# A decoder layer with a 32-expert MoE: SyncE stores the normalised tokens ahead of a ring load instead of behind it

## Chip, cores and metric

The kernel runs on 1 core of a Trainium2 chip. The time is device microseconds (us) of one launch, the median of several runs. Three runs of the kernel before gave 1505.03, 1505.16 and 1508.83 us, median 1505.16.

## What is computed

One layer of a hybrid decoder, 512 tokens of width 1024, all in float32. The part that matters here comes after the mixer (SSD heads and windowed attention), whose result is the residual h:

```
h = x + concat[SSD(u), SWA(u)] @ w_out
u = rmsnorm(h, norm_ffn_g)                       # the normalised tokens
logits = u @ w_router + b_router
top_val, top_idx = top_k(logits, 4);  gate = softmax(top_val)
for e in range(32):                              # at most 128 tokens per block
    hid = clamped_swiglu(u[tokens of e] @ w1[e] + b1[e])
    h[tokens of e] += gate * (hid @ w2[e] + b2[e])
y = rmsnorm(h, norm_final_g)
```

## The kernel before

All weights come as one stream of chunks, each 128 partitions x 2048 floats (1 MB), into a ring of 12 slots in SBUF. Each chunk is split in two for the products: ScalarE rounds it (`w_hi`, line 586), and VectorE subtracts (`w_lo`, line 595, `low_of`), which counts `lo_done` up and so frees the ring slot. TensorE multiplies high by high, high by low and low by high (lines 1027, 1028 and 1033) and counts `chunk_used` up. There are three pairs of `w_hi`/`w_lo` buffers.

SyncE (SP) issues every load of the stream, in a hand-written order, each behind a wait for the count that frees its slot. Each engine runs its own program in order; a wait holds up all that is behind it on that engine.

Before the MoE loop lies the router stage. VectorE makes the normalised tokens `u2[t]`, a tile of 128 tokens each, in two pairs (`tokens(0, 2)` and `tokens(2, TT)`, line 452, count `u_made`). SP stores each tile to the DRAM tensor `u_dram` (line 1266, `u_stored`). When all four stores have landed, GpSimd gathers the tokens of expert 0 and of expert 1 from `u_dram` into `xe` (line 662), each of them also behind its list of slots (`slot_info`, line 838). TensorE transposes `xe` (line 1064); ScalarE and VectorE split it into `xe_hi` (line 719) and `xe_lo` (line 843); then the products of expert 0 begin.

VectorE's program from the second pair of tokens on is, in order: position lists, slot lists of experts 0 and 1 with the low parts of the gates and of b2 and the adding of the b2 terms to h (`constants`, line 907, count `acc_made`) between them, the low part of the third chunk of expert 0 (`low_of(..., LEAD + 3, ...)`), the low parts of b1 (lines 911 and 913), the selector for expert 0 (line 827), then `xe_lo`. The first half of w1 of expert 0 is chunks 0 to 3 of the loop; `EARLY` is 3, so the first three are split in the router stage.

SP's program in the same stretch is, in order: the last loads of the prologue, `second_load(0)` and `second_load(1)` (chunks of the second round into slots 0 and 1, line 601), four loads of b1 (line 1262), `second_load(2)`, which waits for `lo_done` to count the third chunk's low part, the four stores of the tokens, each behind `u_made`, and then `moe_sync`. That function waits for the first two token stores (they share memory with slot 11), loads slot 11 (line 606), stores the four tiles of h to `acc_dram` behind `acc_made` (line 614), waits for these stores and loads slots 9 and 10 (line 606), and goes on with `second_load(3)` and so on. From there on each load waits for the count of its slot (lines 601 and 626).

The last line of the MoE work is the scatter of each expert's output into `acc_dram` (line 671), and a final stage normalises and stores y.

Of the kernel before, what the change touches and what calls it, by code (L numbers as in the profile page):

```python
# [116 lines left out]
def build(nc, stream, x, w_dt, vectors, consts, rel_bias, norm_ffn_g, norm_final_g, w_router,  # L117
          b1, b2, out):
    _, where = shape_constants()


# [20 lines left out]
    off = SMALL  # L142
    main_w = sum(where[n][1] for n in MAIN_CONSTS)
    vec_w = sum(w for _, w in VECTORS)
    main = at("main", [P, main_w], F32, off); off += (4 * main_w + 31) // 32 * 32
    vec = at("vec", [P, vec_w], F32, off); off += (4 * vec_w + 31) // 32 * 32
# [162 lines left out]
    with ExitStack() as ctx:  # L309
# [259 lines left out]
        EARLY = 3  # L569
# [29 lines left out]
        def second_load(sp, m):  # L599
            sp.wait_ge(lo_done, LEAD + m + 1)  # L600
            sp.dma_start(ring[EXPERT_SLOT[m]][:, :], stream[N_PRO + PER_EXPERT + m, :, :]
                         ).then_inc(w_loaded[EXPERT_SLOT[m]], 16)

        def moe_sync(sp):
            def first_load(m):
                sp.dma_start(ring[EXPERT_SLOT[m]][:, :], stream[N_PRO + m, :, :]
                             ).then_inc(w_loaded[EXPERT_SLOT[m]], 16)

            sp.wait_ge(u_stored[0], 32)
            first_load(SLOTS - 1)  # L610

            for t in range(TT):
                sp.wait_ge(acc_made, t + 1)
                sp.dma_start(acc_dram[t * P:(t + 1) * P, :], h[:, t, :]).then_inc(acc_stored[t // 2], 16)
            for i in range(2):
                sp.wait_ge(acc_stored[i], 32)
                first_load(LOW_SLOTS + i)
            for m in range(EARLY, PER_EXPERT):
                second_load(sp, m)

            def rounds(first, base):
                with sp.Fori(first, E) as r:
                    for m in range(PER_EXPERT):
                        slot = EXPERT_SLOT[m]
                        sp.wait_ge(lo_done, (r + base) * PER_EXPERT + (LEAD - PER_EXPERT + m + 1))
                        sp.dma_start(ring[slot][:, :], stream[bass.ds(r * PER_EXPERT + (N_PRO + m), 1),
                                                              :, :]
                                     .rearrange("o p c -> (o p) c")).then_inc(w_loaded[slot], 16)

            rounds(2, 0)  # L630
            sp.wait_ge(count_made, 1)
            most = sp.value_load(n_max_u[0:1, 0:1], min_val=0, max_val=T)
            with sp.If(most > P):
                with sp.Fori(1, TT) as b:
                    with sp.If(most > b * P):
                        rounds(0, b * E)

            sp.wait_ge(moe_over, 1)
            for t in range(TT):
                sp.dma_start(fin[t][:, :], acc_dram[t * P:(t + 1) * P, :]).then_inc(acc_loaded, 16)  # L640
                if t == 0:
                    sp.dma_start(fin_g[:, :], norm_final_g.partition_broadcast(P)
                                 ).then_inc(acc_loaded, 16)
            for t in range(TT):
                sp.wait_ge(fin_made, t + 1)
                sp.dma_start(out[t * P:(t + 1) * P, :], fin[t][:, :]).then_inc(out_stored, 16)
            sp.wait_ge(out_stored, 16 * TT)
# [162 lines left out]
        def moe_dve(dve):  # L810
# [3 lines left out]
            def low(j, g):  # L814
                slot, _, parts = chunk_slot(j)
                low_of(dve, slot, g * PER_EXPERT + (IT + j + 1), parts)
# [370 lines left out]
        def _(sp):  # L1187
# [72 lines left out]
            sp.wait_ge(chunk_used, N_IN + N_OUT)  # L1260
            for i in range(4):
                sp.dma_start(b1_raw[E * i:E * i + E, :], b1[:, :]).then_inc(b1_loaded, 16)
            second_load(sp, EARLY - 1)
            for t in range(TT):
                sp.wait_ge(u_made, t + 1)
                sp.dma_start(u_dram[t * P:(t + 1) * P, :], u2[t][:, :]).then_inc(u_stored[t // 2], 16)
            moe_sync(sp)


# [859 lines left out]
```

## Time and profile before

| | |
|---|---|
| median of the runs | 1505.16 us |
| the profiled execution's own time | 1504.86 us |
| its span | 1503.0 us |
| TensorE busy | 1427.6 us (95%) |
| VectorE busy | 1234.0 us (82%) |
| ScalarE busy | 995.1 us (66%) |
| GpSimd busy | 157.6 us (10%) |
| moved by DMA | 467.28 MB, mean 311 GB/s |
| mean granted TensorE clock | 0.975 |

The router stage lies between some 240 and 310 us of the span and the loop over the 32 experts from there to some 1470 us. Starts of instructions are us from the start of the span. A busy share says little on what a change is worth: what matters is who waits for whom at one place.

### The profile page before, as it was taken

The numbers are of one execution on the slowest core, as the hardware profiler recorded it, in microseconds if no ns is written. First come the engines' busy times: TensorE is split into PE (matmuls) and PEld (weight loads), VectorE is DVE, ScalarE is ACT, GpSimd is POOL, SyncE is SP. The second block draws the span as 40 slices with busy tenths as digits, with TensorE's granted clock in tenths as the row PEclk, the third lists the DMA queues.
The fourth block names the chain that finished last, engine by engine and source line by source line (L and its number), as shares of the span: only waits on it lengthen the run. The fifth ranks groups of instructions, "written<-read, shape, count | busy, mean of one in ns | idle before, by whom it ended". The sixth has DMA issues, their size and how long they took to land.

```text
span 1503.0 us, 20758 instructions
## 1 busy us (share of the span) xinstructions
PE 1427.6 (95%) x6878; PEld 1178.4 (78%) x6878; DVE 1234.0 (82%) x1267; ACT 995.1 (66%) x935; POOL 157.6 (10%) x100
## 2 busy tenths in 40 slices
PE   6999898379999999999999999999999999999996
PEld 4778787368888888888888888888888888888884
DVE  6485354649999999999999998999999999999986
ACT  5445644047777777777777777777777777777773
POOL 0000120001111111111111111111111111111101
PEclk9999998589999999999999999999999999999998
DMA  8311305379999999999999999999999999999954
GB/s 301 108 56 58 126 29 208 118 278 358 373 374 377 376 376 365 375 369 379 372 371 374 367 372 381 373 364 377 377 371 372 373 375 371 372 372 368 375 213 142
DMA packets 73734, 467.28 MB, mean 311 GB/s; under 512 B 9173, under 2 KB 10750, under 8 KB 23006
## 3 DMA queue, kind: packets, MB, share of 16 engines
q1 hardware_dynamic: 64622, 433.75, 75.2%
q0 software_dynamic: 9072, 33.03, 8.3%
q8 instruction: 21, 0.34, 0.1%
q14 instruction: 19, 0.16, 0.0%
HBM read 443.67 MB, written 23.08 MB: 311 GB/s over the span
## 4 chain that ended last, share of the span: by engine, by line
PE 91%; DVE 3%; ACT 3%; DMA 2%; issue 1%; SPq 0%; POOL 0%; DVEq 0%; ACTq 0%; POOLq 0%
PE psum L1027 23%; PE psum L1028 23%; PE psum L1033 23%; PE psum L1042 2%; PE psum L1064 2%; PE psum L1802 2%; PE psum L1072 2%; PE psum L1053 2%; PE psum L1804 2%; PE psum L1803 2%; PE psum L1792 1%; PE psum L1794 1%; PE psum L1793 1%; DVE w_lo L595 1%; PE psum L1915 1%
## 5 line engine op out<-in xcount | busy, mean ns | idle before, releaser
L595 DVE TENSOR_TENSOR w_lo<-ring,w_hi 128x2048 fp32r<-128x2048 f32 x384 | 876.6, 2290 | 99.0 <-ACT w_hi L586 98.7
L586 ACT ACTIVATE w_hi<-ring 128x2048 fp32r<-128x2048 f32 x384 | 735.4, 1916 | 143.5 <-PE psum L1033 143.5
L1027 PE MATMUL psum<-w_hi,xe_hi 128*128 128x512 f32 x1024 | 410.3, 401 | 0.9 <-issue 0.9
L1028 PE MATMUL psum<-w_hi,xe_lo 128*128 128x512 f32 x1024 | 401.8, 392 | 0.0
L1033 PE MATMUL psum<-w_lo,xe_hi 128*128 128x512 f32 x1024 | 276.1, 391 | 0.2 <-DVE w_lo L595 0.2
L1033 PEld LDWEIGHTS psum<-w_lo,xe_hi 128*128 128x128 f32 x1024 | 192.7, 188 | 42.7 <-DVE w_lo L595 0.6
L1027 PEld LDWEIGHTS psum<-w_hi,xe_hi 128*128 128x128 f32 x1024 | 192.9, 188 | 41.5 <-issue 1.6
L1028 PEld LDWEIGHTS psum<-w_hi,xe_lo 128*128 128x128 f32 x1024 | 193.2, 189 | 39.5
L1027 PE MATMUL psum<-w_hi,hid_hi 128*128 128x512 f32 x512 | 205.7, 402 | 1.4 <-DVE hid_lo L863 1.4
L1028 PE MATMUL psum<-w_hi,hid_lo 128*128 128x512 f32 x512 | 200.0, 391 | 0.0
L662 POOL DMA_INDIRECT xe<-u_dram,slot_token x32 | 74.0, 2312 | 619.7 <-DVE slot_row L838 559.1
L1033 PE MATMUL psum<-w_lo,hid_hi 128*128 128x512 f32 x512 | 137.2, 390 | 0.0
L1033 PEld LDWEIGHTS psum<-w_lo,hid_hi 128*128 128x128 f32 x512 | 96.1, 188 | 20.6
L1027 PEld LDWEIGHTS psum<-w_hi,hid_hi 128*128 128x128 f32 x512 | 96.2, 188 | 20.1 <-DVE hid_lo L863 1.7
L1028 PEld LDWEIGHTS psum<-w_hi,hid_lo 128*128 128x128 f32 x512 | 96.3, 188 | 18.4
L719 ACT ACTIVATE xe_hi<-psum 128x512 fp32r<-128x512 f32 x64 | 38.4, 600 | 100.8 <-PE psum L1064 100.8
L671 POOL DMA_INDIRECT acc_dram<-y_sb,slot_row x31 | 56.8, 1831 | 456.3 <-ACT y_sb L738 456.3
L730 ACT ACTIVATE hid_hi<-psum 128x512 fp32r<-128x512 f32 x64 | 38.3, 599 | 98.9 <-PE psum L1072 98.9
L1064 PE MATMUL psum<-main,xe 128*128 128x128 f32 x256 | 39.1, 276 | 24.8 <-DMA xe<-u_dram,slot_token 24.7
L843 DVE TENSOR_TENSOR xe_lo<-psum,xe_hi 128x512 fp32r<-128x512 f32 x64 | 44.0, 687 | 20.2 <-ACT xe_hi L719 20.1
L1802 PE MATMUL psum<-xg_hi,w_hi 128*128 128x512 f32 x112 | 46.0, 411 | 14.1 <-DVE w_lo L1529 14.1
L1064 PEld LDWEIGHTS psum<-main,xe 128*128 128x128 f32 x256 | 32.2, 142 | 33.7 <-issue 25.4
(267 smaller groups left out, 1392.2 us busy)
## 6 DMA issues: line engine op xcount, KB each, us to landing
ring<-stream SPq DMA_DIRECT2D x399, 1024.0 KB, 7.2
acc_dram<-h SPq DMA_DIRECT2D x5, 512.0 KB, 10.9
h<-x SPq DMA_DIRECT2D x1, 2048.0 KB, 9.1
u_dram<-u SPq DMA_DIRECT2D x4, 512.0 KB, 8.5
fin<-acc_dram SPq DMA_DIRECT2D x4, 512.0 KB, 6.4
y<-fin SPq DMA_DIRECT2D x4, 512.0 KB, 2.6
bias_flipped<-band_dram SPq DMA_DIRECT2D x1, 1024.0 KB
b_raw<-b SPq DMA_DIRECT2D x4, 256.0 KB, 7.1
```

The costliest lines, as they stand in the source:

```text
L586: nc.scalar.activation(w_hi[parts][:, :], ring[ringslot][:, :], ACT.Copy).then_inc(hi_done, 1)
L595: nc.vector.tensor_tensor(w_lo[parts][:, :], ring[ringslot][:, :], w_hi[parts][:, :].bitcast(F32), ALU.subtract).then_inc(lo_done, 1)
L662: G.indirect_dma_start(out=xe[e % 2][:, :], out_offset=None, in_=u_dram[:, :], in_offset=bass.IndirectOffsetOnAxis(ap=slot_token[:, e:e + ...
L671: G.indirect_dma_start(out=acc_dram[:, :], out_offset=bass.IndirectOffsetOnAxis(ap=slot_row[:, e:e + 1], axis=0), in_=y_sb[e % 2][:, :], i ...
L719: A_(xe_hi[par][:, 4 * i:4 * i + 4, :].rearrange("p k s -> p (k s)"), bank[at], ACT.Copy).then_inc(xt_hi_made, 1)
L730: A_(hid_hi[half][:, :, :].rearrange("p f s -> p (f s)"), bank[HT], ACT.Copy).then_inc(hid_hi_made, 1)
L843: V.tensor_tensor(xe_lo[par][:, 4 * i:4 * i + 4, :].rearrange("p k s -> p (k s)"), bank[at], f(xe_hi[par][:, 4 * i:4 * i + 4, :] .rearrang ...
L1027: MM(outs[n], xh[:, k0 + i, :], wh[:, i, cols], start=(first and i == 0), stop=False)
L1028: MM(outs[n], xl[:, k0 + i, :], wh[:, i, cols], start=False, stop=False)
L1033: ins = MM(outs[n], xh[:, k0 + i, :], wl[:, i, cols], start=False, stop=(last and i == 1))
L1064: ins = nc.tensor.transpose(bank[to][:, P * k:P * k + P], xe[par][:, P * (4 * i + k):P * (4 * i + k) + P], ident)
L1802: MM(dst, w3h[:, k, cols], xg_hi[:, k, :], start=(k == 0), stop=False)
```

## The change

Two statements of SP's program change places: the third of the second-round loads now stands behind the four token stores. Nothing else is changed; the same instructions wait for the same counts.

```diff
@@ -1260,10 +1260,10 @@
             sp.wait_ge(chunk_used, N_IN + N_OUT)
             for i in range(4):
                 sp.dma_start(b1_raw[E * i:E * i + E, :], b1[:, :]).then_inc(b1_loaded, 16)
-            second_load(sp, EARLY - 1)
             for t in range(TT):
                 sp.wait_ge(u_made, t + 1)
                 sp.dma_start(u_dram[t * P:(t + 1) * P, :], u2[t][:, :]).then_inc(u_stored[t // 2], 16)
+            second_load(sp, EARLY - 1)
             moe_sync(sp)
```

## Rows read from the trace of the kernel before

**Rows 1.** The page, part 4: the chain that ended last, by engine.
```profile
PE 91%; DVE 3%; ACT 3%; DMA 2%; issue 1%; SPq 0%; POOL 0%; DVEq 0%; ACTq 0%; POOLq 0%
```

**Rows 2.** Waits of TensorE, 240 to 345 us: total, times, longest us.
```profile
PE psum L1064 <- DMA xe<-u_dram,slot_token: 24.7, 1, 24.7
```

**Rows 3.** The chain of work in order of time, 240 to 340: start, us, what.
```profile
259.36 7.95 DMA b_raw<-b
...
268.39 0.95 ACT b_hl L439
...
285.29 2.21 DVE w_lo L595
...
289.84 9.20 DMA u_dram<-u
...
299.99 8.30 DMA xe<-u_dram,slot_token
308.42 1.94 PE psum L1064 x8
...
311.04 0.77 PE psum L1027
```

**Rows 4.** The timeline of SP, 235 to 335 us: start, us, instructions.
```profile
287.90 2.40 SPq L1266 DMA_DIRECT2D u_dram<-u  x4
296.56 0.33 SPq L606 DMA_DIRECT2D ring<-stream  x1
296.93 3.01 SPq L614 DMA_DIRECT2D acc_dram<-h  x4
308.56 3.98 SPq L606 DMA_DIRECT2D ring<-stream  x2
```

**Rows 5.** The timeline of VectorE in the same stretch.
```profile
258.34 2.48 DVE L452 SCALAR_TENSOR_TENSOR u<-h,rms,ffn_g 128x1024 f32<-128x1024 f32 x2 [0.91 <-POOL rms L653]
...
269.47 0.17 DVE L491 TENSOR_REDUCE gsum<-gexp 128x4 f32<-128x16 f32 x1
...
272.09 2.48 DVE L452 SCALAR_TENSOR_TENSOR u<-h,rms,ffn_g 128x1024 f32<-128x1024 f32 x2
...
278.59 0.22 DVE L838 SCALAR_TENSOR_TENSOR slot_row<-main,valid,psum 128x1 uint32<-128x1 f32 x1
...
289.90 0.23 DVE L827 CAST sel<-main 128x128 fp32r<-128x128 f32 x1
310.24 1.48 DVE L843 TENSOR_TENSOR xe_lo<-psum,xe_hi 128x512 fp32r<-128x512 f32 x2 [20.12 <-ACT xe_hi L719]
```

**Rows 6.** The timeline of TensorE, its last products before the wait.
```profile
281.69 2.05 PE L1121 MATMUL psum<-b_hl,gates_hl 96*128 96x512 f32 x4
```

**Rows 7.** Stretches: length, engines' busy us (instructions), granted clock, DMA share, GB/s.
```profile
266.00:287.00 21.00, 11.20 (x40) 9.24 (x40) 19.80 (x53) 2.70 (x4) 0.00 (x0) 0.50 0.00 0
...
314.00:316.00 2.00, 2.00 (x7) 1.52 (x7) 0.00 (x0) 0.00 (x0) 0.00 (x0) 0.60 0.88 352
...
311.00:1440.00 1129.00, 1128.46 (x5289) 931.86 (x5290) 1018.59 (x885) 828.46 (x615) 126.63 (x60) 1.00 0.99 369
```

**Rows 8.** Tiles xe (whole span), y (whole span), ring (230 to 340): durations, landings.
```profile
L662 POOL DMA_INDIRECT xe<-u_dram,slot_token x32: 1012/2412/2417, 300.0 to 1411.1; - x32
DMA to landing us min/median/max: 8.3/9.9/10.8
...
DMA to landing us min/median/max: 2.6/2.6/2.7
...
DMA to landing us min/median/max: 4.7/6.6/14.0
```

**Rows 9.** The timeline, 345 to 352 us: expert 2's slot list and its gather.
```profile
349.18 0.22 DVE L838 SCALAR_TENSOR_TENSOR slot_row<-main,valid,psum 128x1 uint32<-128x1 f32 x1
...
350.34 2.13 POOL L662 DMA_INDIRECT xe<-u_dram,slot_token  x1 [47.74 <-DVE slot_row L838]
```

**Rows 10.** The timeline of ScalarE, 326 to 342 us: the high part from slot 9.
```profile
334.16 1.92 ACT L586 ACTIVATE w_hi<-ring 128x2048 fp32r<-128x2048 f32 x1 [0.41 <-PE psum L1033]
```

## Prediction, made before the result was known

> **What bounds the kernel now.** Read the chain of work that ended last first: 91% of it is TensorE [rows 1], so a change off TensorE pays only where TensorE waits. For the long stretch, 311 to 1440 us, the table of stretches shows TensorE busy 1128.46 of 1129.00 us at the full granted clock (1.00, the 2.4 GHz level) [rows 7]. The MoE loop therefore runs at TensorE's own pace, and whatever moves its start moves its end by as much. Then take TensorE's waits ahead of the loop: the longest is 24.7 us, the first transposes of expert 0's tokens waiting for the gather [rows 2]. The reader should see that one wait of this size stands directly before a stretch with no wait.
>
> The chain tells how the wait comes about [rows 3]. VectorE's low part of the third expert chunk runs from 285.29 for 2.21 us, to 287.50. SP has stood at exactly this count; only then does it issue the four token stores (287.90 [rows 4]). The last one's transfer takes 9.20 us from 289.84. The gather starts at 299.99 and lands 8.30 us later, at 308.29; the transposes begin at 308.42 and the first product at 311.04. The tokens themselves were ready long before: VectorE made two from 258.34 (2.48 us) and two from 272.09 (2.48 us, to 274.57) [rows 5]. So the stores stand behind a wait that has nothing to do with them, for 287.90 - 274.57 = 13.3 us at least.
>
> **The change, part by part.**
> (1) The first two stores. The last b1 load goes out at 259.36 [rows 3], so SP is free near 259.8; the first token tile is done at 258.34 + 1.24 = 259.58 and the second at 260.82 [rows 5]. They go out near 259.9 and 260.9. Nobody needs them before the last one has landed.
>
> (2) The last two stores follow u_made at about 273.3 and 274.57 [rows 5]; with some 0.5 us of issue each (four took 2.40 us [rows 4]) the last is out by 275.1. The DMA queues are idle there: share 0.00 over 266 to 287 [rows 7]. Transfer time in an idle queue: the 512 KB stores of y landed in 2.6 us, beside 9.20 us for the loaded case [rows 8, 3]. The real value lies nearer 2.6, since nothing is queued, which gives 277.7; 9.20 would give 284.3.
>
> (3) The gather of expert 0. It needs the stores and the slot list: slot_row is written at 278.59 + 0.22 = 278.81 [rows 5]. For expert 2 slot_row was written at 349.18 + 0.22 = 349.40 and GpSimd started its gather at 350.34 [rows 9]; with the same 0.94 us it starts at 279.75. Stores landing at 277.7 are thus hidden by the slot list. The landing took 8.3 us at the least, 9.9 median, 10.8 at most, every time beside other traffic [rows 8]; a direct 512 KB store in an idle queue took 2.6 [rows 8]. Here the queue is idle, so I take something under 8.3, with 2.6 and 10.8 as the bounds: landed between 282.4 and 290.6, at 288.05 or earlier by my choice.
>
> (4) What is late next. TensorE itself is occupied until 281.69 + 2.05 = 283.74 [rows 6]; then it can transpose. But the first product needs the low part of xe, and VectorE makes it in its program order: after the low part of chunk three, the two bias parts and the selector, which end at 289.90 + 0.23 = 290.13 [rows 5]. None of these reads anything that SP brings by the moved stores, so 290.13 stays. Before, the xe low part started at 310.24 and the product at 311.04, 0.80 us later [rows 5, 3]. After: xe low part at 290.15, product at 290.95. The shift is 311.04 - 290.95 = **20.09 us**. The gather doesn't decide this while the transposes start by 290.95 - (311.04 - 308.42) = 288.33, that is, while it lands by 288.2; my value of at most 288.05 just fits, and a landing in an idle queue fits with several us to spare. A landing at 290.6 would put the transposes at 290.7 and cost 2.4 us.
>
> (5) The clock. TensorE is at half clock (0.50, 1.2 GHz) through the wait, and in 314 to 316 us the mean is 0.60, so it rose near 315.6, 4.6 us after the first product and 7.2 us after the first transpose [rows 7, 3]. In the new order transposes and products are no longer adjacent: the rise comes 4.6 to 7.2 us after the product. The products that run in the extra 2.6 us take twice as long as at full clock, so this costs 0 to 1.3 us; a clock that stayed high would give 2.3 us back, for which nothing speaks, as it is 0.50 over all of 266 to 287 [rows 7]. I take **+0.5 us**.
>
> (6) The ring load that moves behind the stores, and all that SP issues after it. SP waits at the third and fourth token tile until 274.57, long before the low part that releases the load (287.50). The load goes out at 287.5 as before: cost nothing, covered by VectorE's 13 us of other work; without that cover each us of late tokens would make one ring load a us late, and that slot is read again only in the next expert. Behind it the eleventh-slot load (296.56 before) comes near 287.9, and the four accumulator stores (296.93, 3.01 us) from 288.3 to 291.3 [rows 4]. The two last ring loads of the first round wait for these stores; before, that was 308.56, 11.6 us after the first store's issue, and 308.56 + 3.98 - 0.33 = 312.2 for the second [rows 4]. The same distances from 288.3 give 299.9 and 303.6. ScalarE read the earlier of them at 334.16 [rows 10], so now it will want it at 334.16 - 20.09 = 314.1. Ring loads landed in 4.7 to 14.0 us, median 6.6 [rows 8]: 306.5, at worst 313.9. Just in time at worst, so cost 0; a miss would be measured in tenths of a us.
>
> (7) b1. The two early stores stand right behind the b1 loads, whose last transfer takes 7.95 us from 259.36 and releases ScalarE's b1 parts (the second starts at 268.39 and takes 0.95), then the exponential that VectorE's sum at 269.47 needs [rows 3, 5]. That is a path with no slack into VectorE's string. If the queue served the stores beside b1 rather than after it, b1 would land later by at most their own 1 MB, 2.6 to 2.7 us at the loop's 369 GB/s and a little more [rows 7]. The row that bears on it: behind one ring load and the first two token stores, 2 MB, SP's next load was released at 296.56, whereas the last two stores landed at 299.04 (289.84 + 9.20) [rows 4, 3]: first in, first out. I take 0, with 2.8 us as the upper bound. On this the Trainium skill (DMA: Bandwidth & Descriptors, "Queues, rings and completion order") says that each DMA engine consumes the descriptors of a ring in order but that a later one may finish its write first; by the first half the sum stands, by the second b1 could slip by a fraction of the 2.8 us. The trace's order of landings agrees with the first half.
>
> The sum against the profiled execution: 1504.86 us (span 1503.0 and 1.86 around it) - 20.09 + 0.5 = 1485.3. The median of the runs, 1505.16, lies 0.3 above it: **1485.6**.
>
> **Rivals.**
> A. The gather becomes the last to arrive. For: all its landings took 8.3 us or more, and the limit is 288.2. It also runs beside a busy VectorE now: the issues took 1.01 us at the shortest but 2.41 in the median, in the loop where VectorE is busy [rows 8]. With 1.4 us more of issue on 8.3 it lands at 289.45 and the product starts at 292.2, a time of 1486.9; at 10.8 it is 1488.0. Against: an idle queue. The Trainium skill (DMA: Bandwidth & Descriptors, "SWDGE vs HWDGE vs iDMA") says that GpSimd writes its descriptors into SBUF rings, a state from which VectorE locks it out in its two-port modes; the longer issues beside VectorE agree with it.
> B. b1 slips by the two early stores (7): 1485.6 + 2.7 = 1488.3. For: no slack at 269.47. Against: order of landings.
> C. The gain is given back, since the loop is paced by the ring's transfers rather than by TensorE: then an earlier start finds no chunk, and the time stays within 1501 to 1505. For: DMA share 0.99 at 369 GB/s. Against: in the same row TensorE idles 0.54 us in 1129 [rows 7].
> D. Slower. The two ring loads that wait for the accumulator stores come too late. They are issued 8.9 us after the first product instead of 2.5 us before it, and from a landing at 314.1 each us stops TensorE for one. To end slower than before, the chunk must land later than 334.2, 34 us after issue, against 14.0 at the longest [rows 8, 10]; at 340 it would be 1505.2 + 5.8 = 1511.
> E. It doesn't do what it says: the stores are held by something else and the gather goes out as before, 1505. Against: both token pairs are on VectorE's timeline before 275 [rows 5].
>
> **From here to the numbers.** Forecast 0.77 (1484.5 to 1486.3); A 0.09; B 0.08; C and E together 0.04; D 0.02. From the bounds: 1505.16 - 20.09 - 2.3 = 1482.8 at the low end; at the high end B and A's first case together, 1485.6 + 2.7 + 1.3 = 1489.6. What a measurement of this kernel can tell from no change is about 0.3%, 4.5 us; so faster holds forecast, A and B, 0.94; same 0.04; slower 0.02.
>
> **What would show it.** Right: token stores near 260 and from 273; the gather's issue near 279.7; transposes ahead of 288; the xe low part at 290.1 with no idle time of VectorE before it; first product near 291; waits of TensorE after it under 1 us. A wait of VectorE for the high part of xe means A; ScalarE's b1 part later than 267.3, B; a wait of ScalarE for a ring load near 314, D; waits of TensorE all over the loop, C. The forecast is wrong if VectorE's string ends elsewhere than at 290.1.

## The result, and the profile after

The changed kernel took 1483.75 us (median of 4 runs, 1481.08 to 1484.34); the kernel before, run beside it, 1506.99 us (1505.03 to 1511.68). The ratio is 0.9838, 95% interval 0.9809 to 0.9866. The profiled execution took 1484.34 us with a span of 1482.4, where it was 1504.86 and 1503.0. So the kernel is faster, by 20.5 us between the two profiled executions, and by 23.2 us between the medians, or 24.4 if the ratio is put on 1505.16. These don't agree, and the first experiment below is about that. The last is the one to hold against the forecast: 1505.16 times 0.9838 is 1480.8 us.

The wait that stood ahead of the loop is nearly gone. Waits of TensorE in the changed kernel, 240 to 1440 us (line waited for, total, times, longest; it answers [rows 2]):

```profile
PE psum L1027 <- issue: 4.3, 2, 4.1
PE psum L548 <- DVE mask L488: 4.1, 1, 4.1
PE psum L1053 <- DVE onehot L822: 3.1, 1, 3.1
PE psum L1792 <- DVE smix_lo L1748: 3.0, 1, 3.0
PE psum L1064 <- DMA xe<-u_dram,slot_token: 1.0, 1, 1.0
```

The 24.7 us for the gather are 1.0. A new entry is the first line: 4.1 us in which TensorE stands between the transposes and the first product. The view calls this "issue", which means that it names no releaser. The timelines and two of the experiments say for whom it waits. First SP of the changed kernel (answers [rows 4]):

```profile
257.91 2.07 SPq L1262 DMA_DIRECT2D b_raw<-b  x4
260.03 15.05 SPq L1265 DMA_DIRECT2D u_dram<-u  x4
287.68 0.33 SPq L601 DMA_DIRECT2D ring<-stream  x1
288.06 0.43 SPq L606 DMA_DIRECT2D ring<-stream  x1
288.53 2.30 SPq L614 DMA_DIRECT2D acc_dram<-h  x4
299.30 2.85 SPq L606 DMA_DIRECT2D ring<-stream  x2
302.20 24.67 SPq L601 DMA_DIRECT2D ring<-stream  x9
```

The four stores are issued from 260.03 to 275.08, each as its tile is ready. The ring load still goes out when the third low part is done. Then GpSimd and VectorE (answer [rows 5] and [rows 9]):

```profile
279.98 1.29 POOL L662 DMA_INDIRECT xe<-u_dram,slot_token  x1 [21.59 <-DVE slot_row L838]
```

```profile
269.63 0.17 DVE L491 TENSOR_REDUCE gsum<-gexp 128x4 f32<-128x16 f32 x1 [0.19 <-ACT gexp L441]
...
278.75 0.21 DVE L838 SCALAR_TENSOR_TENSOR slot_row<-main,valid,psum 128x1 uint32<-128x1 f32 x1
...
285.37 2.28 DVE L595 TENSOR_TENSOR w_lo<-ring,w_hi 128x2048 fp32r<-128x2048 f32 x1
287.68 1.22 DVE L911 TENSOR_TENSOR b_hl<-b_raw,b_hl 32x1024 fp32r<-32x1024 f32 x1
288.82 1.21 DVE L913 SCALAR_TENSOR_TENSOR b_hl<-b_raw,b_hl 32x1024 fp32r<-32x1024 f32 x1
290.06 0.23 DVE L827 CAST sel<-main 128x128 fp32r<-128x128 f32 x1
290.20 1.28 DVE L843 TENSOR_TENSOR xe_lo<-psum,xe_hi 128x512 fp32r<-128x512 f32 x2
```

The gather waits for the slot list and no longer for the stores. The last row has no idle time in brackets, where [rows 5] had 20.12 us: VectorE goes from its bias parts and the selector straight into the low part of xe. The timeline of TensorE shows the rest (answers [rows 3, 6]):

```profile
281.86 2.05 PE L1121 MATMUL psum<-b_hl,gates_hl 96*128 96x512 f32 x4
284.91 1.94 PE L1064 MATMUL psum<-main,xe 128*128 128x128 f32 x8 [0.99 <-DMA xe<-u_dram,slot_token]
290.99 0.77 PE L1027 MATMUL psum<-w_hi,xe_hi 128*128 128x512 f32 x1 [4.14 <-issue]
```

The gather started at 279.98 and its landing took 4.79 us in the chain. The loop behind it is what it was, as the stretch from 291 to 1420 us shows (columns as in [rows 7]):

```profile
291.00:1420.00 1129.00, 1128.52 (x5290) 932.37 (x5291) 1018.47 (x885) 828.52 (x615) 126.69 (x60) 1.00 1.00 373
```

**Where the 20.6 us of span went.** From the last b2 products (281.69 before, 281.86 after) to the first product of expert 0 (311.04, 290.99) it was 29.35 us and is 9.13: 20.22 less. The router stage ended 0.17 later. From the first product to the first bias product (321.44, 301.22), a stretch in which the clock rises, it was 10.40 and is 10.23. From there to the end of the span 1181.56 and 1181.18. So -20.22 + 0.17 - 0.17 - 0.38 = -20.6. Below, "the distance" is always that from the start of the last b2 products to the start of the first product of expert 0. I use these marks as they leave out what differs from one execution to the next ahead of them.

### The profile page after: what moved, and what is told of

Same layout as the page of the kernel before. It is cut to its first block, busy times and chain, and to the rows that moved or that the text cites. A ratio compares the mean times of both kernels' runs of the same rounds, so it can differ in the third digit from the quotient of the medians.

```text
span 1482.4 us, 20758 instructions
## 1 busy us (share of the span) xinstructions
PE 1427.7 (96%) x6878; PEld 1178.9 (80%) x6878; DVE 1233.7 (83%) x1267; ACT 994.9 (67%) x935; POOL 157.7 (11%) x100
## 4 chain that ended last, share of the span: by engine, by line
PE 91%; DVE 3%; ACT 3%; issue 1%; DMA 1%; POOL 0%; SPq 0%; DVEq 0%; ACTq 0%; POOLq 0%
PE psum L1027 24%; PE psum L1028 23%; PE psum L1033 23%; PE psum L1042 2%; PE psum L1064 2%; PE psum L1802 2%; PE psum L1072 2%; PE psum L1804 2%; PE psum L1803 2%; PE psum L1053 2%; PE psum L1792 1%; PE psum L1794 1%; PE psum L1793 1%; PE psum L1915 1%; PE psum L1889 1%
## 5 line engine op out<-in xcount | busy, mean ns | idle before, releaser
L1033 PEld LDWEIGHTS psum<-w_lo,hid_hi 128*128 128x128 f32 x512 | 96.1, 188 | 20.6
L1028 PEld LDWEIGHTS psum<-w_hi,hid_lo 128*128 128x128 f32 x512 | 96.4, 188 | 18.3
L863 DVE TENSOR_TENSOR hid_lo<-psum,hid_hi 128x512 fp32r<-128x512 f32 x64 | 44.0, 687 | 9.9 <-ACT hid_hi L730 9.9
L852 DVE TENSOR_SCALAR lin<-psum 128x512 f32<-128x512 f32 x64 | 43.6, 681 | 1.7 <-PE psum L1033 1.7
L858 DVE SCALAR_TENSOR_TENSOR lin<-sig,lin 128x512 f32<-128x512 f32 x64 | 43.7, 683 | 0.9 <-ACT sig L726 0.9
```

The source lines that it names most:

```text
L852: V.tensor_scalar(lin[:, :], bank[LINEAR[half]], 1.0 + LIMIT, 1.0 - LIMIT, ALU.min, ALU.max).then_inc(lin_made, 1)
L858: V.scalar_tensor_tensor(lin[:, :], sig[:, :], GLU_TOP, lin[:, :], ALU.min, ALU.mult).then_inc(hid_made, 1)
L863: V.tensor_tensor(hid_lo[half][:, :, :].rearrange("p f s -> p (f s)"), bank[HT], f(hid_hi[half][:, :, :].rearrange("p f s -> p (f s)")), A ...
L1028: MM(outs[n], xl[:, k0 + i, :], wh[:, i, cols], start=False, stop=False)
L1033: ins = MM(outs[n], xh[:, k0 + i, :], wl[:, i, cols], start=False, stop=(last and i == 1))
```

## The experiments

**The changed kernel and the kernel before, again.** No edit in either.

> The changed kernel as it is, measured in more rounds. The trace of the changed kernel has the first product of expert 0 at 290.99 where it was 311.04, 20.05 us earlier, and a span 20.6 us shorter, while the first four timed runs gave a ratio of 0.9838, that is 24.4 us on 1505.16. Theory 1 (the shift is all there is, and the surplus of some 4 us is the spread between single executions): ratio near 1 - 20.5/1505 = 0.9864. Theory 2 (the change gives 4 us more than the profiled execution shows): ratio near 0.984 again, and executions of the changed kernel below 1482.

> The kernel before against itself. It shows how far the ratio of two equal kernels strays: theory 1 wants single executions that spread over 4 us or more, with the granted clock of the slower ones lower, and a ratio of 1.000 within some 0.002. Theory 2 wants a spread well under 2 us. Its profile shows whether the 24.7 us wait of TensorE for the gather is there in every execution.

The changed kernel: 1483.8 us (4 runs, 1482.36 to 1486.71), the kernel before 1504.74 (23 runs, 1501.57 to 1510.03), ratio 0.9862, interval 0.9841 to 0.9883. The kernel before as a kernel of its own: 1504.76 (12 runs, 1501.41 to 1510.29), ratio 1.0004, interval 0.9992 to 1.0015. Single executions of one kernel thus differ by nearly 9 us, and the slower ones show the lower mean clock (0.980 at 1501.41, 0.972 at 1510.29); the 55 executions of the kernel before in all later comparisons lie between 1500.16 and 1510.29, median 1504.6. Theory 1 stands: 0.9862 is 20.8 us on 1505.16, and two of the first four executions before (1508.83 and 1511.68) lay high. The first ratio lies just outside this interval (0.9841 at its low end), while the two intervals overlap, so the runs alone don't rule out a little more than 20.8 us. But the traces show no 4 us beyond the distance: in this second pair the spans differ by 18.3 us (1499.6 and 1481.3), of which the distance gives 20.4 and the rest of the two executions takes 2.1 back.

The traces show part of the spread. TensorE's timeline of the kernel before in the execution ahead of the prediction:

```profile
244.88 0.76 PE L1792 MATMUL psum<-w_hi,smix_hi 128*128 128x512 f32 x1 [3.02 <-DVE smix_lo L1748]
...
269.45 0.64 PE L548 MATMUL psum<-mask,main 128*128 128x32 f32 x2 [4.10 <-DVE mask L488]
```

and in the repeated one:

```profile
245.27 0.47 PE L1792 MATMUL psum<-w_hi,smix_hi 128*128 128x512 f32 x1 [3.02 <-DVE smix_lo L1748]
...
265.05 0.63 PE L548 MATMUL psum<-mask,main 128*128 128x32 f32 x2 [4.08 <-DVE mask L488]
```

The same products start at half clock in one execution (0.76 us) and at full clock in the other (0.47), and from the start of these products to the mask's products it is 24.57 us against 19.78, 4.8 apart. Of these 4.8 us 2.1 are left at the first b2 products (33.38 us from the same start against 31.29). VectorE's timeline of the repeated kernel before says why:

```profile
267.78 0.17 DVE L491 TENSOR_REDUCE gsum<-gexp 128x4 f32<-128x16 f32 x1 [2.79 <-ACT gexp L441]
```

In the execution with the quicker start VectorE waits 2.79 us for the exponential behind b1, in the other not at all. The changed kernel shows both too: repeated, it took 19.8 us to the mask's products, the wait was 3.18 us, and the distance from the last b2 products to the first product 9.13 us (279.96 to 289.09) again, beside 29.53 in the repeated kernel before (279.99 to 309.52).

**Half of the change: only the first pair of stores ahead.**

```diff
             for t in range(TT):
+                if t == 2:
+                    second_load(sp, EARLY - 1)
                 sp.wait_ge(u_made, t + 1)
                 sp.dma_start(u_dram[t * P:(t + 1) * P, :], u2[t][:, :]).then_inc(u_stored[t // 2], 16)
-            second_load(sp, EARLY - 1)
             moe_sync(sp)
```

> One half of the change: only the first two token stores stand ahead of the ring load, the third and fourth stay behind it. My theory says that the gather waits for the last store, so almost nothing is gained: the last two go out at 287.9 and 288.4 behind one ring load rather than behind a ring load and 1 MB of stores, so they land up to 2.7 us earlier than the 299.0 of before, and the first product starts at 308.3 to 311.0; ratio 0.998 to 1.000. A rival in which the early pair makes the gain (shorter queue at the end) would give more than 5 us. It also shows b1 behind the early pair alone: landed at 267.3 as before (first in, first out) or up to 2.8 us later.

1500.88 us (10 runs), ratio 0.9974, interval 0.9960 to 0.9987. The distance is 26.14 us (279.44 to 305.58), 3.4 less than the 29.53 of the kernel before on the same chip. So most of the gain needs the second pair, as I held, but the half is worth more than the 2.7 us at most that I expected. The chain of this kernel:

```profile
283.03 2.21 DVE w_lo L595
...
286.12 8.05 DMA u_dram<-u
...
295.12 7.71 DMA xe<-u_dram,slot_token
```

and that of the kernel before, repeated:

```profile
283.58 2.21 DVE w_lo L595
...
288.13 9.10 DMA u_dram<-u
...
298.18 8.59 DMA xe<-u_dram,slot_token
```

From the end of the low part (285.24 and 285.79) to the last store landed it is 8.9 against 11.4 us, 2.5 less, of which two issues fewer in SP's queue are part; that was in the expectation. The rest, 0.9 us, is a gather that lands in 7.71 instead of 8.59 us. I had left that out. The early pair did not slow b1: its last transfer took 8.70 us here and 8.71 in the kernel before, repeated.

**Which of the two is last, the gather or VectorE?** Two kernels: one with a line more in GpSimd's program, one with a step of VectorE's moved. Of the first, and of the three kernels with a held gather that follow, there is one execution each; they are read by their traces alone.

```diff
             for i in range(2):
                 pool.wait_ge(u_stored[i], 16 * TT // 2)
+            pool.wait_ge(acc_made, 2)
             most = []
```

> The changed kernel in which GpSimd holds the first gather until VectorE has added the second b2 tile to h (282.0 in the trace of the changed kernel; the gather started at 279.98 there). It tells whether the gather or VectorE's string sets the start. My theory: with 0.94 us of sequencer time and 4.8 us of landing it lands at 287.8, just inside the limit of 288.2 worked out ahead of the change, so the distance from TensorE's last b2 products to its first product of expert 0 stays 9.1 us (281.86 to 290.99), though the gather starts some 3 us later. If the gather decides, that distance grows by 3.

The distance is 9.13 us (282.00 to 291.13), with the gather 3.3 us later. GpSimd's and TensorE's timelines of this kernel:

```profile
283.24 1.29 POOL L662 DMA_INDIRECT xe<-u_dram,slot_token  x1 [24.52 <-DVE slot_row L839]
```

```profile
288.13 1.94 PE L1065 MATMUL psum<-main,xe 128*128 128x128 f32 x8 [4.07 <-DMA xe<-u_dram,slot_token]
291.13 0.76 PE L1028 MATMUL psum<-w_hi,xe_hi 128*128 128x512 f32 x1 [1.07 <-issue]
```

TensorE waited 4.07 us for the gather, and it cost nothing: the gather doesn't decide. The transposes began 6.13 us behind the b2 products, and the limit of 288.33 in the prediction is 6.47 behind them in the changed kernel's trace. The other side moves VectorE's work:

```diff
                 if first:
                     constants(2)
-                    low_of(dve, EXPERT_SLOT[2], LEAD + 3, (LEAD + 2) % SPLITS)
                     bias_low()
...
                         x_part(base, 0, 0)
                         x_part(base, 0, 1, HT)
+                        if first:
+                            low_of(dve, EXPERT_SLOT[2], LEAD + 3, (LEAD + 2) % SPLITS)
```

> The changed kernel with one step of VectorE moved: the low part of the third chunk comes behind the low part of xe (it is needed only by the third chunk's products). My theory says that after the change VectorE's string sets the start of expert 0: the xe low part then starts at 287.9 instead of 290.2, and the first product at 288.7 instead of 291.0; the transposes of xe start at 284.9 and allow 287.5. So 2.3 us less than the changed kernel, 1482.0 where that has 1484.3. A rival, the gather as the last to arrive, expects no change. SP's third ring load of the second round goes out 3.5 us later, which should cost nothing.

1481.37 us (4 runs), ratio 0.9848, interval 0.9825 to 0.9871. The medians differ by 2.4 us from the changed kernel's 1483.8, but the intervals overlap, so the distance has to carry it: 6.93 us (281.77 to 288.70) instead of 9.13. VectorE's and TensorE's timelines:

```profile
287.77 0.23 DVE L827 CAST sel<-main 128x128 fp32r<-128x128 f32 x1
287.92 1.28 DVE L843 TENSOR_TENSOR xe_lo<-psum,xe_hi 128x512 fp32r<-128x512 f32 x2
289.12 2.28 DVE L595 TENSOR_TENSOR w_lo<-ring,w_hi 128x2048 fp32r<-128x2048 f32 x1
```

```profile
288.70 0.76 PE L1028 MATMUL psum<-w_hi,xe_hi 128*128 128x512 f32 x1 [1.90 <-issue]
```

The low part of xe starts at 287.92, where I had put 287.9, and the product follows. Both runs say the same: after the change VectorE's string sets the start.

**How far may the gather slip?** The same hold, until the fourth b2 tile and until the third chunk's low part.

```diff
+            pool.wait_ge(acc_made, 4)      # the one kernel
+            pool.wait_ge(lo_done, LEAD + 3)      # the other
```

> The same with the hold until the fourth b2 tile is added (285.45). The gather starts near 286.4, 6.4 us later than in the changed kernel; its landing in a queue that gets a ring load at 287.7 takes 4.8 to 6 us, so 291.2 to 292.4, past the limit of 288.2 by 3.0 to 4.2. My theory: the distance from the last b2 products to the first product is 12.1 to 13.3 us and VectorE waits for the high part of xe. If it stays 9.1, something else than both sets the start.

> The same with the hold until the low part of the third chunk (287.65): the stores are early, but the gather is released by the very count that released the stores before the change. The gather starts near 288.6 and meets the ring loads and the stores of h, so it lands in 4.8 to 8.3 us, at 293.4 to 296.9; the distance to the first product is 14.3 to 17.8 us, where the kernel before had 29.4 and the changed one 9.1. So 11.5 to 15 us of the 20.2 come from taking the store's own transfer off the path, the rest from the earlier release of the gather and its empty queue.

Both came out longer than I expected, 12.1 to 13.3 and 14.3 to 17.8 us. The distances are 18.48 us (280.28 to 298.76) and 18.99 us (281.74 to 300.73). The gathers landed 11.0 to 11.1 us after their start in the first and 9.4 to 10.2 us in the second, where they took 4.8 to 5.1 in the kernel with the shortest hold. From that one to the first of these two GpSimd starts 3.4 us later against the b2 products (1.24 and 4.65 us behind them), and the first product comes 9.35 us later. The second kernel also splits the gain of the change. Its stores are early, while its gather is released by the count that released the stores before: 29.35 - 18.99 = 10.4 us come from the stores' own way through the queue, and 18.99 - 9.13 = 9.9 from the earlier gather in an empty queue. I had expected 11.5 to 15 for the former. GpSimd's timeline of the first:

```profile
284.93 2.31 POOL L662 DMA_INDIRECT xe<-u_dram,slot_token  x1 [29.22 <-issue]
287.54 1.80 POOL L662 DMA_INDIRECT xe<-u_dram,slot_token  x1 [0.30 <-issue]
```

Two things changed at once: the issue takes 2.31 us instead of 1.29, and SP's ring loads and the stores of h go out from 286.10 on. The next kernel takes the second away.

```diff
+            for i in range(2):
+                sp.wait_ge(xe_loaded[i], 16)
             second_load(sp, EARLY - 1)
             moe_sync(sp)
```

> e3_gather_acc4 (gather of the changed kernel held until the fourth b2 tile is added) with a second hold: SP issues nothing behind the token stores until both gathers have landed. In e3_gather_acc4 the gather took 2.31 us to issue (1.29 in the changed kernel) and landed 11.0 us after its start (4.8), 18.5 us between the last b2 products and the first product. Two theories for these 6 us. The queue: the ring load and the h stores, released 1.2 us after the gather's start, share the DMA engines with it; then the landing falls to 4.8 plus at most 1.0 for the longer issue, and the distance to 12.3 to 13.5 us. GpSimd's issue beside VectorE's subtraction: then the landing stays over 8 us with nothing else in the queue. The ring loads of slots 9 to 11 come later by up to 8 us, which may add a stall behind the first product.

The distance is 13.16 us (281.61 to 294.77), and the landings took 5.8 to 5.9 us, though the issue is as long:

```profile
286.25 2.31 POOL L662 DMA_INDIRECT xe<-u_dram,slot_token  x1 [27.93 <-issue]
288.87 1.80 POOL L662 DMA_INDIRECT xe<-u_dram,slot_token  x1 [0.31 <-issue]
```

The theory of the queue holds. In the chains the first gather takes 4.75 us in the kernel with the shortest hold, 5.76 here and 11.08 with the queue shared: the longer issue costs 1.0 us and the shared queue 5.3. The execution took 1488.58 us against 1491.12 for the same kernel with the queue full. Its distance is 5.3 shorter; the rest of the difference is ahead of the marks and in the clock's rise (11.05 us from the first product to the first bias product here, 9.67 there), and there is no stall of TensorE over 0.2 us behind the first product, although the ring loads of slots 9 to 11 came 6.5 to 8.7 us later.

**Can b1 be taken off the path?** From the products that can start at half clock, shown above, to the mask's products the traces take 24.5 to 24.6, 21.4 to 21.5 or 19.8 us. Wherever that was 21.5 or less with b1 in its old place, VectorE waited 2.0 to 3.4 us for it. This kernel is the one with the moved low part, and issues b1 sooner:

```diff
             sp.wait_ge(smix_ps, TT)
+            for i in range(4):
+                sp.dma_start(b1_raw[E * i:E * i + E, :], b1[:, :]).then_inc(b1_loaded, 16)
             for m in range(5, LOW_SLOTS):
                 expert0_chunk(m)
             for m in range(EARLY - 1):
                 second_load(sp, m)
             sp.wait_ge(chunk_used, N_IN + N_OUT)
-            for i in range(4):
-                sp.dma_start(b1_raw[E * i:E * i + E, :], b1[:, :]).then_inc(b1_loaded, 16)
```

> The changed kernel with the low part of the third chunk behind the low part of xe (as in e5_low3_last), and with the four b1 loads issued ahead of the last four first-round loads of the ring, so that they land near 250 instead of 265 to 267. In three of the six traces so far VectorE waits 2.8 to 3.2 us for the exponential behind b1, in the others 0 to 0.2. My theory: that wait goes, so the kernel gains 0 to 3 us on e5_low3_last, 1478.5 to 1481, and the span from the mask's products to the b2 products is 7.1 us in every execution instead of 7.1 to 10.0. A rival: the ring loads of slots 5 to 8, now up to 2.7 us later, or the second-round loads hold up an engine, and the time is that of e5_low3_last or longer.

> e5_low3_last again, to be compared with e6b_b1_early on the same chip. From the distances in the traces: 6.9 us between the last b2 products and the first product (9.1 in the changed kernel), ratio to the kernel before 0.985.

> e6_b1_early again, beside e5b_low3_last. If the early b1 loads take VectorE's wait for the exponential away in every execution, its median lies 1 to 3 us below that of e5b_low3_last, ratio to the kernel before 0.983 to 0.984; if the first comparison was only the spread of single executions, the two are equal within 1 us.

First: 1478.70 us (6 runs, 1475.77 to 1485.94), ratio 0.9833, interval 0.9806 to 0.9859. Beside each other: 1481.12 (4 runs) with b1 early, ratio 0.9853, interval 0.9836 to 0.9869, and 1481.14 (5 runs) without, ratio 0.9864, interval 0.9844 to 0.9883. VectorE's sum has no wait in either trace with b1 early, and 3.42 us in the one without it beside them:

```profile
267.96 0.17 DVE L491 TENSOR_REDUCE gsum<-gexp 128x4 f32<-128x16 f32 x1 [3.42 <-ACT gexp L441]
```

That comparison alone isn't fair, as the one without took 19.8 us to the mask's products, and the two with b1 early took 24.5 and 21.5. But the kernel with the gather held to the third low part has the old place of b1 and the pace of the latter, on the same chip (246.04 to 267.53, against 245.70 to 267.17). It waited 2.05 us, and the one with b1 early didn't:

```profile
269.53 0.17 DVE L491 TENSOR_REDUCE gsum<-gexp 128x4 f32<-128x16 f32 x1 [2.05 <-ACT gexp L441]
```

```profile
267.04 0.16 DVE L491 TENSOR_REDUCE gsum<-gexp 128x4 f32<-128x16 f32 x1
```

Its first b2 products come 8.64 us behind the mask's instead of 10.77. The kernel with the queue kept clear ran at this pace too, and waited 1.97 us. So at one pace the early b1 loads took away a wait of 2 us, by one trace with them and two without. Whether the median gains by it is not shown: in the first comparison four of its six executions lie below all nine of the kernel without (1479.27 and up), in the second the medians differ by 0.02 us. The moved low part is worth about 2.2 us by its distance.

## Why the prediction was right and where it failed

(1), (2) **The stores**: right. The last store had landed by 277, where the DMA share falls to 0.00, ahead of the slot list at 278.96. (3) **The gather**: start 279.98 for 279.75, landing 4.79 us, between my bounds of 2.6 and 10.8 and well under the 8.3 I worked with; the transposes at 284.91, limit 288.33.

(4) **What is late next**: right, to 0.05 us. The low part of xe at 290.20 for 290.15, the product at 290.99 for 290.95, a shift of 20.05 for 20.09; the kernel with the short hold and the one with the moved low part show that VectorE's string decides. The price of a late landing, one us for each behind the limit, held as well: in the three kernels with a late gather the transposes began 4.07, 9.39 and 9.90 us behind the limit (6.47 us after the b2 products), and the first product came 4.03, 9.35 and 9.86 us behind that of the changed kernel. What failed is the landing time that I put into two of the expectations. I took it as a property of the gather, while it depends on what SP issues beside it: 4.8 us alone, 9.4 to 11.1 beside the ring loads and stores of h released by the third low part. Beside them it passes even the upper bound of step (3), 10.8, by 0.3.

(5) **The clock**: wrong in sign. I added 0.5 us because transposes and products are apart; the stretch took 0.17 us less. The granted clock is 0.50 up to 295 us and 0.90 from 295 to 296, so it rose no later behind the first product than before. Over all traces of this study the stretch lies between 9.6 and 11.1 us without regard to that gap.

(6) **The ring loads**: right. The two that wait for the stores of h went out at 299.30 and near 301.8, for 299.9 and 303.6, ScalarE read the first at 313.93, where I had 314.1, and waited for none.

(7) **b1**: nearly 0. Its last transfer took 7.92 us for 7.95, and VectorE waited 0.19 us. (The pair of stores is 1.05 MB, which is 2.84 us at 369 GB/s, so rival B's 2.7 is a little short.) In the executions with a router stage of 19.8 us the wait is 2.79 us in the kernel before and 3.18 to 3.42 in the kernels with all stores ahead, 0.4 to 0.6 more. But the kernel with one pair ahead, whose program is the same until b1 has landed, has 2.76, so the difference can't be put down to the stores. What I missed is that "no slack" holds only for the slower router stage: in the quicker ones b1 is late in both kernels.

**The numbers**: the forecast of 1485.6 lies 1.85 us above the median of the changed kernel, 1483.75, and that median is inside the range. But against the kernel before the first runs gave more: 1505.16 times 0.9838 is 1480.8, under my low end of 1482.8 by 2.0. The step that failed is the making of the range. Its low end held one term, the clock at 2.3 us, and took the three runs before as the kernel's time; the spread of single executions, 1500.16 to 1510.29, had no term, though even those three runs lay 3.8 us apart and the prediction itself says that a measurement tells 4.5 us from no change. With more runs the ratio is 0.9862, 1484.4 us, inside the range. The mechanism and its size hold, 20.05 us by the trace; the surplus of the first ratio is, as far as the runs tell, spread.

**The rivals**: A and B did not happen, beyond the 0.19 us of B. C fell with the loop's row and with the held gathers: wherever the first product moved, the end moved with it, and the time from the first bias product to the end stayed within 1180.1 to 1181.6 us in the traces. D and E didn't occur.

## What to carry to other kernels

Read a queue of waits for the one that has nothing to do with what stands behind it, here a wait for a freed buffer ahead of stores that everyone needs; then follow the stores' reader to the next thing late, as it sets the gain. A transfer on the critical path should be out and landed before the bulk loads are released: here its landing took 4.8 us alone and 9.4 to 11.1 beside them. A range for a difference of two medians needs a term for how far single executions differ, ahead of any term of the mechanism.

## What was not expected of the hardware

A gather of 512 KB landed 4.0 to 5.1 us after its start in an idle queue and 11.1 us when a ring load followed 1.2 us behind it. Being first by a little doesn't protect it: with its issue taking 2.31 us there was next to nothing moved before SP's loads came, as the stretches of that kernel show (columns as in [rows 7]):

```profile
284.00:286.00 2.00, 0.00 (x0) 0.00 (x0) 2.00 (x1) 0.00 (x0) 1.07 (x1) 0.50 0.00 0
286.00:288.00 2.00, 0.00 (x0) 0.00 (x0) 1.97 (x3) 0.00 (x0) 1.70 (x2) 0.50 0.38 66
288.00:290.00 2.00, 0.00 (x0) 0.00 (x0) 0.68 (x2) 0.00 (x0) 1.34 (x1) 0.50 0.99 414
```

The length of GpSimd's issue depends on the VectorE instruction that it meets. Beside additions with one operand in PSUM, and beside an idle VectorE, the first gather's took 1.29 us and the second's 1.01. In the kernel held to the fourth b2 tile they took 2.31 and 1.80 (284.93 to 287.24, 287.54 to 289.34), beside these instructions, both of whose operands lie in SBUF:

```profile
283.79 2.29 DVE L595 TENSOR_TENSOR w_lo<-ring,w_hi 128x2048 fp32r<-128x2048 f32 x1
286.10 1.22 DVE L912 TENSOR_TENSOR b_hl<-b_raw,b_hl 32x1024 fp32r<-32x1024 f32 x1
287.25 1.21 DVE L914 SCALAR_TENSOR_TENSOR b_hl<-b_raw,b_hl 32x1024 fp32r<-32x1024 f32 x1
```

The first issue ended 1.16 us after the instruction under way at its start (286.08), the second 0.88 after its own (288.46). With the queue kept clear it was 1.17 and 0.89. With the hold to the third low part the issue began 0.19 us ahead of the end of such an instruction, took only 1.35 and ended 1.16 after it. In the loop of the kernel before, 30 issues of 2.03 to 2.42 us began during a subtraction of line 595 and ended 0.88 to 0.95 us after it. So the issue looks as if it waits out the VectorE instruction that it meets and then takes nearly its usual time; it is not slowed by the next one. In the prediction I cited the Trainium skill (DMA: Bandwidth & Descriptors, "SWDGE vs HWDGE vs iDMA") for a lock between the two engines in VectorE's two-port modes. The ends fit a wait of this sort, while no run here shows that VectorE ran in such a mode.
